# The order of the first loads in an eight-core decoder layer: x tiles, modulation weights and bias rows

### What is the reference?

```python
mod = silu(c) @ w_ada + b_ada
sh1, sc1, gt1, sh2, sc2, gt2 = split(mod, 6)
h = rmsnorm(x, g_norm1) * (1 + sc1) + sh1
proj = h @ w_in + b_in                  # z | GLU pair | gate logits
u, v = split(gelu(z), 2); v = layernorm(v)
a = spatial_gating(u, v) @ w_pa + b_pa  # 128-position chunks
glu = ga * sigmoid(gb)
bb = silu(layernorm(causal_conv31(glu))) @ w_pb + b_pb
x = x + gt1 * ((sigmoid(g_a) * a + sigmoid(g_b) * bb) @ w_o)
x = x + gt2 * ffn(rmsnorm(x, g_norm2) * (1 + sc2) + sh2)
y = rmsnorm(x, g_final)
```

### What does the change do?

X tiles 0 and 1 go on SyncE's queue and tiles 2 and 3 on ScalarE's, at the head of its program. Tiles 4 to 16 wait on SyncE for the fourth quarter of the modulation weights in place of the third. The bias rows are loaded behind x tile 7, and VectorE splits them after GLU unit 15. GpSimd's wait for the split, ahead of its load of `hist`, stays where it is.

```diff
 # act_program
+        for tt in (2, 3):
+            e.dma_start(out=XIN[tt], in_=xc[tt * 128:(tt + 1) * 128, :]).then_inc(d_x[tt], 16)
         e.wait_ge(d_const, 32)
         act(cT, CCF, AF.Silu).then_inc(a_cT, 1)
 # dve_program
-
-        e.wait_ge(p_ident, 2)
-        e.wait_ge(d_rows, 32)
-        for p in (0, 32):
-            seq.on(e.tensor_scalar(out=negm[p:p + 2, :], in0=ident32[p:p + 2, p + 1:p + 2], scalar1=-1.0, scalar2=None, op0=ALU.mult))
-            n = seq.on(e.tensor_copy(out=BRT[p:p + 2, :], in_=BRF[p:p + 2, :]))
-            e.wait_ge(v_seq, n)
-            stt(BR[p:p + 2, :], BRT[p:p + 2, :], negm[p:p + 2, 0:1], BRF[p:p + 2, :], ALU.mult, ALU.add).then_inc(v_br, 1)
+        def bias_rows():
...
             glu(n)
+            if n == 15:
+                bias_rows()
 # sp_program
-        for tt in range(NTT):
-            if tt == 4:
+        for tt in (0, 1):
+            e.dma_start(out=XIN[tt], in_=xc[tt * 128:(tt + 1) * 128, :]).then_inc(d_x[tt], 16)
+        e.wait_ge(d_ada[3], 16)
+        for tt in range(4, NTT):
+            if tt == 8:
                 e.dma_start(out=BRF[0:2, :], in_=rows[0:2, :]).then_inc(d_rows, 16)
                 e.dma_start(out=BRF[32:34, :], in_=rows[2:4, :]).then_inc(d_rows, 16)
-                e.wait_ge(d_ada[2], 16)
             if tt >= NXIN:
                 e.wait_ge(v_xn, tt - NXIN + 1)
```

More of the change, by code:

```diff
@@ L901, in dve_program @@
         e.memset(negh, -0.5).then_inc(v_const, 1)
-        e.wait_ge(p_ident, 2)
-        e.wait_ge(d_rows, 32)
-        for p in (0, 32):
-            seq.on(e.tensor_scalar(out=negm[p:p + 2, :], in0=ident32[p:p + 2, p + 1:p + 2], scalar1=-1.0, scalar2=None, op0=ALU.mult))
-            n = seq.on(e.tensor_copy(out=BRT[p:p + 2, :], in_=BRF[p:p + 2, :]))
-            e.wait_ge(v_seq, n)
-            stt(BR[p:p + 2, :], BRT[p:p + 2, :], negm[p:p + 2, 0:1], BRF[p:p + 2, :], ALU.mult, ALU.add).then_inc(v_br, 1)
+        def bias_rows():
+            e.wait_ge(p_ident, 2)
+            e.wait_ge(d_rows, 32)
+            for p in (0, 32):
+                seq.on(e.tensor_scalar(out=negm[p:p + 2, :], in0=ident32[p:p + 2, p + 1:p + 2], scalar1=-1.0, scalar2=None, op0=ALU.mult))
+                n = seq.on(e.tensor_copy(out=BRT[p:p + 2, :], in_=BRF[p:p + 2, :]))
+                e.wait_ge(v_seq, n)
+                stt(BR[p:p + 2, :], BRT[p:p + 2, :], negm[p:p + 2, 0:1], BRF[p:p + 2, :], ALU.mult, ALU.add).then_inc(v_br, 1)
         def ada(blk, bk):
```

### What did one profiled run look like?

The page is one execution under the profiler, slowest core; times in us unless marked ns, Lnnn a source line. Parts: engine busy times, 40 slices in busy tenths (PEclk is TensorE's granted clock), DMA queues, the critical chain, the costliest instruction groups (busy, mean ns, idle before and its releaser), DMA issues.

```text
span 1318.8 us, 19206 instructions; the slowest of 8 cores (1306.8 to 1318.8 us)
## 1 busy us (share of the span) xinstructions
PE 1156.7 (88%) x6987; PEld 629.6 (48%) x7058; DVE 554.4 (42%) x979; ACT 385.3 (29%) x626; POOL 110.3 (8%) x217
## 2 busy tenths in 40 slices
PE   0599982289989899999999889999998899999987
PEld 0356452273345466555554456666653344444433
DVE  0465340385889754434445564222222341212225
ACT  1353231182223456531223544111100231111012
POOL 2121010003210100000000001000000010000000
PEclk9899996599989999999999899999999799999989
DMA  9994739601051111135436205344321558544132
GB/s 179 237 177 85 168 53 181 156 11 56 1 112 20 31 33 33 33 62 152 76 65 135 73 1 96 65 76 70 64 57 23 114 146 141 79 72 67 32 72 112
DMA packets 45058, 112.55 MB, mean 85 GB/s; under 512 B 19700, under 2 KB 19956, under 8 KB 44152
## 3 DMA queue, kind: packets, MB, share of 16 engines
q0 software_dynamic: 18144, 68.69, 31.6%
q1 hardware_dynamic: 26824, 42.64, 10.5%
HBM read 164.40 MB, written 17.04 MB: 138 GB/s over the span
## 4 chain that ended last, share of the span: by engine, by line
PE 74%; DVE 8%; DMA 6%; issue 4%; SPq 4%; ACT 4%; DVEq 0%; POOL 0%; ACTq 0%; POOLq 0%
PE ps L356 64%; PE ps L490 5%; PE ps L353 4%; SPq L1344 4%; DMA brf<-rows 3%; DVE ps L887 2%; DMA W<-wp 2%; ACT tw L708 2%; DVE st L1019 1%; DVE ps L884 1%; ACT sqj L708 1%; DVE X L884 1%; PE ps L485 1%; DVE nB L884 1%; DMA cbb<-conv_b 1%
## 5 line engine op out<-in xcount | busy, mean ns | idle before, releaser
L356 PE MATMUL ps<-hT,W 128*128 128x384 bf16 (+1 forms) x1573 | 317.4, 351 | 4.8 <-DVE hT L890 2.9
L356 PEld LDWEIGHTS ps<-hT,W 128*128 128x128 bf16 x1600 | 156.1, 99 | 133.8 <-issue 11.0
L356 PE MATMUL ps<-W,act 128*128 128x512 bf16 x732 | 169.0, 391 | 17.5 <-DMA W<-wp 16.7
L356 PE MATMUL ps<-h2a,W 128*128 128x384 bf16 x1056 | 172.7, 326 | 1.4 <-ACT sg L708 1.1
L884 DVE TENSOR_TENSOR act<-ps,sg 128x384 bf16<-128x384 f32 (+1 forms) x110 | 67.0, 610 | 246.8 <-PE ps L356 242.9
L356 PE MATMUL ps<-h2b,W 128*128 128x512 bf16 x690 | 151.4, 379 | 0.7
L1226 POOL DMA_DIRECT2D W<-wp x120 | 64.6, 546 | 905.8 <-PE ps L356 905.8
L356 PEld LDWEIGHTS ps<-h2a,W 128*128 128x128 bf16 x1056 | 103.2, 98 | 69.6 <-issue 2.0
L708 ACT ACTIVATE sg<-ps 128x384 f32<-128x384 f32 (+1 forms) x110 | 58.6, 533 | 254.2 <-PE ps L356 254.1
L356 PEld LDWEIGHTS ps<-W,act 128*128 128x128 bf16 x748 | 74.0, 100 | 112.4 <-issue 28.9
L356 PEld LDWEIGHTS ps<-h2b,W 128*128 128x128 bf16 x704 | 68.9, 98 | 83.0
(11 more groups left out here) (109 smaller groups left out, 1013.5 us busy)
## 6 DMA issues: line engine op xcount, KB each, us to landing
W<-wp POOLq DMA_DIRECT2D x116, 512.0 KB, 8.7
xin<-xc SPq DMA_DIRECT2D x17, 512.0 KB, 14.6
X<-xc SPq DMA_DIRECT2D x17, 512.0 KB, 15.9
y<-X SPq DMA_DIRECT2D x17, 512.0 KB, 2.6
xg<-stg SPq DMA_DIRECT2D x8, 576.0 KB, 9.3
x<-xg SPq DMA_DIRECT2D x8, 576.0 KB, 8.8
adaw<-wada POOLq DMA_DIRECT2D x4, 1024.0 KB, 21.8
taps<-taps POOLq DMA_DIRECT2D x1, 1536.0 KB, 22.5
```

Source lines behind the costliest of these rows:

```text
L356: return e.matmul(out, lhsT=lhsT, rhs=rhs, start=k == 0, stop=k == last)
```

### What were the times without the change?

| | |
|---|---|
| Time, median of 3 runs | 1318.1 us (1317.38 to 1320.0) |
| Time of the profiled execution | 1319.88 us |
| Its span on the slowest core | 1318.8 us |
| Spans of the 8 cores | 1306.8 to 1318.8 us |
| Mean granted TensorE clock by core | 0.957 to 0.963 |
| TensorE matmuls busy | 1156.7 us, 88% |
| VectorE, ScalarE busy | 554.4 us, 42%; 385.3 us, 29% |
| TensorE busy from 0 to 45 us | 0.08 us |
| TensorE busy from 45 to 60 us | 10.92 us |
| TensorE busy from 75 to 190 us | 113.85 of 115 us |

### What did the forecast say?

It took the start as bound by the bias rows' load and the last modulation weight: 16 us won at the first GLU matmul, 9.5 kept past x tile 7, at most 1 for the split; 1309 us, range 1303.5 to 1314.5.

### What happened to the run time?

The kernel needs nearly the same time, 0.32% less.

The changed kernel takes 1316.1 us in the median of 20 runs, against 1321.2 us for the kernel before on the same chip. The medians, here and in the experiments, hold some executions in which one die ran slower, and the ratios leave them out: here 0.9968, 95% interval 0.9960 to 0.9975. That is 4.2 us of about 1320, faster by more than 0.2%, where 9 us (1318.1 to 1309) had been forecast. The time lies above the forecast range.

What follows compares the result with a forecast made beforehand.

Steps and rivals of the forecast that it cites:

- The first GLU matmul: Start of the GLU projection on TensorE: first matmul near 43 and not at 59.34, 16 us earlier.
- The terms listed for it: From the last modulation weight at 37.0: last 32 modulation matmuls 0.9, modulation 1.4, hT 3.0 us.
- The last modulation weights: Arrival before the first GLU matmul: landing kept at 37.0 us, because the bytes ahead stay the same.
- lost to x tile 7: After two GLU units, 9.3 us, TensorE needs x tile 7, put at 55 to 58 us (55.7 before).
- The lead at the transposes of the second block: Transposes after two GLU units: start near 59 instead of 68.46, 9.5 us earlier.
- the way from x tile 7's landing to the transposes: Square, rsqrt and normalising between landing and transposes: about 2.8 us.
- last to the end: Behind the transposes TensorE was almost without idle to 187 us, so the 9.5 us stay to the end.
- The bias split beside unit 16: VectorE's split of the bias rows, 4 us beside GLU unit 16: costs at most 1 us.

### Why was the prediction right in part and wrong in its size?

The change made the kernel 4.2 us faster (ratio 0.9968) because VectorE no longer holds the first normalised tiles back for a load of bias rows that landed at 39.6 us, and no faster because TensorE soon waits for other transfers, the last x tiles of the next block: tile 7 lands at 56.1 us where it landed at 56.5 before. Of the 15.4 us won at the first GLU matmul, 6.4 were left when these tiles were transposed and 4.2 at the end of the GLU units. With the late split of the bias rows alone, the ratio was 0.9939, so that part carries the gain.

- **The first GLU matmul was forecast near 43, 16 us earlier. Right.** It came at 43.1 us in the mean of the cores, 15.4 earlier. (The terms listed for it add up to 42.3; the way from the last weights to this matmul took 6.0 us and not their 5.3.) The last modulation weights landed at 37.1 us against 37.5, so the two queues did move x tiles without making the weights later.
- **Most of it was forecast to be lost to x tile 7, landing at 55 to 58. Right in that landing.** It came at 56.1, though issued 8 us later; with the earlier issue point put back it came at 57.0, on a chip on which the change's own order of loads brought it at 57.7. The DMA engines were fully busy in that stretch, so for this tile the bytes ahead and beside decide, and hardly the time of issue. The Trainium skill, "DMA: Bandwidth & Descriptors", section "Issuing engines are not separate DMA queues", says that transfers started by different engines run on the same 16 DMA engines and interleave, and that several issuers save only issue time. This trace agrees: the last modulation weights and x tile 7 each landed within 0.4 us of where they had landed with one queue fewer. With two weight panels moved behind x tile 5, x tiles 6 and 7 landed at 48.3 and 50.0 and the transposes began at 54.9 instead of 61.1, so the landing of the last tiles is what they waited for.
- **The lead at the transposes of the second block was put at 9.5 us, "68.46" to "near 59". Wrong: 6.4 us.** This is the step that failed first, by two terms. The 68.46 was of the slowest core; the mean of eight cores was 67.5 (0.9 us). And the way from x tile 7's landing to the transposes was put at about 2.8 us, the bare sum of square, reciprocal root and normalisation. It took 5.0 us in the mean, and the transposes came 2.1 us later than forecast. With the earlier issue point put back, ScalarE was free when the tile came, and the way took 3.40 us on every core: the links and the hand-overs between them. In the change x tile 6 landed only 1.4 us ahead of tile 7, and ScalarE, in order, squared it, loaded a table (1.28 us on the slowest core) and did the first sigmoid (0.69 us) before it squared tile 7. The transposes followed the landing of tile 6 by 6.44 us on all eight cores, so the arrival that held them was that of tile 6 (54.7 us), and not that of tile 7, which the forecast followed. Before, all of these tiles had landed by the time ScalarE came to them.
- **The 9.5 us were said to "last to the end", because TensorE was almost without idle time behind. Wrong: 1.9 us went within three units.** The clock after idle time was put at nothing. On the slowest core of the change TensorE stood idle for 8.6 us ahead of these transposes and did them at a granted clock of 0.50, the lower level of 1.2 GHz: 16 transposes took 3.65 us and not 1.91. From the first transpose to unit 3 it took 13.5 us, against 11.6 in the kernel before. When TensorE was held back so that its units began at 52.1 us and not 43.1, it was idle for 1.5 us there in the mean, the transposes took 1.94 us, and that stretch took 11.6 us again: the kernel whose units started 9 us later was no slower (ratio 0.9951). The Trainium skill, "TensorE: Matmul & The Clock Gate", section "What's actually happening", gives an idle TensorE 1.2 GHz and a busy one 2.4; the two rows of 3.65 and 1.91 us agree with that factor of two.
- **The bias split beside unit 16 was priced at 1 us at most. Right.** Unit 16 came 2.5 us late, but TensorE ran two units ahead and by unit 19 all but 0.4 us was made up. The load of the convolution history that waits for the split landed at 134 us and not at 113, and the convolution, whose first matmul stands at 203 us, behind the last GLU unit (188), did not wait for it.

The sum closes: 9.5, less 0.9 for the core that was read, 2.1 for the way from x tile 7 to the transposes, 1.9 for the clock and 0.4 for the split, leaves 4.2 us, as measured.

The parts tell where the rest went. The late split alone gives the transposes at 60.2 us with almost no gap ahead of them and the last GLU unit at 185.4 us; the whole change has 61.1 and 188.3. Of these 2.9 us, 0.9 are the later start of the transposes, and 1.9 are the stretch from there to unit 3, at the lower clock in part (13.5 against 11.6 us). The idle time behind that comes with the two queues, which bring the first GLU units to a time at which the data for the next ones is not there: with both queues kept and the old wait for x tiles 4 to 16 put back, TensorE was idle for 6.0 us and the stretch took 14.1; with both kept and TensorE held back it took 11.6.

What stays open: how much of the clock's 1.9 us can be had back without holding TensorE back. With the gap filled by matmuls whose result is overwritten, only 0.9 us came back at unit 3, because the granted clock then stood at about 0.81 for some 15 us on half of the cores. Nor do the times show that the two queues cost 3 us in all. The intervals of the late split alone (0.9909 to 0.9969) and of the whole change (0.9960 to 0.9975) overlap, so the 2.9 us rest on one profile of each kernel. The kernel with the old wait put back was measured on another chip, where the kernel before took 1324.8 us; six of the seven executions that its ratio of 0.9968 counts took 1316.2 to 1320.5, which by itself would be a larger gain than the change's.

### What carries over to other kernels?

Follow a gain forward to the next arrival that did not move: here 15.4 us at the first matmul were 6.4 at the next point that needed a tile from memory. A part of a change that only brings work to a standstill sooner can cost time: here 1.9 us. When a lead turns into idle time of TensorE, price the restart as well, by rows of the same work at either clock, and price the way from a landing to its use with everything that the engines in between have to do first, not by the durations of the links alone. A start that is limited by bytes is helped by having fewer of them ahead of what is needed next; another queue for the same bytes moved the landing of the last one by only 0.4 us here. The arrival that holds an engine need not be the last one: when an engine takes tiles in order, with other work between them, it can be the one before.

### What did the runs show of the hardware that was not expected?

In three kernels TensorE, busy without a break, was granted a clock of about 0.81 for up to 15 us in the early GLU units: with the bias rows split in front in the changed kernel (0.82 in the mean from 77 to 93 us on one core, 75 matmuls and transposes instead of 93), with two weight panels moved behind x tile 5, and with the gap filled (0.85 from 60 to 77 us on one core). It lasted longest on cores 0 to 3, and cost 1.7 us in the mean in units 4 to 8 in the first two. The profiles of the kernel before, of the change and of the late split alone stand at a granted clock of 1.00 from 77 to 93 us, and no experiment tells what brings it on.
